# From which tile on the DMA queues transpose the normalised x: tile 3 instead of tile 7

### What does this kernel compute?

```python
u = rmsnorm(h, norm_g) @ w_in
pool_in, pool_gate, c_q, c_kv, k_r, attn_gate = jnp.split(u, SPLIT_POINTS, axis=-1)
pool_out = jax.nn.silu(pool_gate) * pool_mixer(pool_in, pool_w, pool_scale)
q = (rmsnorm(c_q, q_norm_g) @ w_q_b).reshape(B, L, N_HEADS, QK_NOPE + QK_ROPE)
kv = (rmsnorm(c_kv, kv_norm_g) @ w_kv_b).reshape(B, L, N_HEADS, QK_NOPE + V_HEAD)
...
attn = mla_attention(q_nope, q_rope, k_nope, k_rope, v, chunk_id).reshape(B, L, D_ATTN)
attn_out = jax.nn.silu(attn_gate) * attn
mix = jnp.concatenate([pool_out, attn_out], axis=-1) @ w_out
h = h + mix          # then the final rmsnorm, without the meta rows
```

### Which lines change?

Tiles 3 to 6 are transposed by DMA, too. In the written-out list their `xtr` stand right behind their `xs`, and the zero matmuls ahead of `xtr` 3 (ten) and `xtr` 5 (two) are gone. A `lat` of a tile from 3 on waits for the DMA in place of the ScalarE copy.

```diff
-XT_DMA = 7
+XT_DMA = 3
...
-    sq0 gb1 sq1 gb2 rot0 xs0 gb0 load0 xtr0 xs1 sq2 xtr1 xs2 lat0 load1 cn0 xs3 xtr2 sq3 lat1 lat2 sq4 xtr3 rot1
-    cn1 ctr0 cn2 xs4 load2 ctr1 ctr2 wa0 lat3 wa1 load3 xtr4 v02 qr00 qr01 sq5 sq6 lat4 xs5 load4 v00 xtr5 xs6
+    sq0 gb1 sq1 gb2 rot0 xs0 gb0 load0 xtr0 xs1 sq2 xtr1 xs2 lat0 load1 cn0 xs3 xtr2 xtr3 sq3 lat1 lat2 sq4 rot1
+    cn1 ctr0 cn2 xs4 xtr4 load2 ctr1 ctr2 wa0 lat3 wa1 load3 v02 qr00 qr01 sq5 sq6 lat4 xs5 xtr5 load4 v00 xs6
     xtr6 qa01 sq7 lat5 cn3 lat6 ctr3 ga10 cn4 ctr4 ga01 v01 load6 v12 cn5 qa11 ga00 qa00 qr10 ctr5 cn6 pg00 ga11
...
     ("xtr", 0): 8, ("lat", 1): 4, ("v", 1, 0): 2, ("wa", 0): 2, ("ctr", 1): 6, ("lat", 5): 2, ("xtr", 1): 2,
-    ("ga", 0, 0): 4, ("v", 0, 0): 2, ("qr", 1, 0): 2, ("lat", 4): 2, ("lat", 0): 8, ("xtr", 5): 2, ("xtr", 3): 10}
+    ("ga", 0, 0): 4, ("v", 0, 0): 2, ("qr", 1, 0): 2, ("lat", 4): 2, ("lat", 0): 8, }
```

### Where does the old version spend its time?

How to read it: one execution, slowest core, us unless ns; L and a number is a source line. 1 busy time by engine, 2 the same in 40 slices (tenths; PEclk the granted TensorE clock), 3 DMA queues, 4 the chain that set the end, 5 groups by cost and what they waited for, 6 DMA issues and landing times.

```text
span 340.5 us, 8055 instructions; the slowest of 8 cores (336.9 to 340.5 us)
## 1 busy us (share of the span) xinstructions
PE 317.5 (93%) x2378; PEld 200.5 (59%) x2378; DVE 215.9 (63%) x464; ACT 202.9 (60%) x430; POOL 62.4 (18%) x129
## 2 busy tenths in 40 slices
PE   5898799989499999999999999999999999999990
PEld 2354356847356755766676656856677656865650
DVE  1338726799578689767876687465674466056735
ACT  2676763676334684487447756566657557675624
POOL 5554840125002130012001200020000000000002
PEclk9999899999899999999999999999999999999997
DMA  6999999389925935481345041420035002500113
GB/s 137 190 245 193 208 228 185 89 168 242 203 56 179 246 89 154 142 196 21 94 132 163 2 95 64 156 62 2 1 126 156 0 2 85 134 2 1 61 65 123
DMA packets 29227, 39.99 MB, mean 117 GB/s; under 512 B 19553, under 2 KB 20081, under 8 KB 29186
## 3 DMA queue, kind: packets, MB, share of 16 engines
q1 hardware_dynamic: 26594, 31.87, 33.8%
q0 software_dynamic: 2448, 7.08, 13.3%
q10 hardware_dynamic: 144, 0.52, 0.5%
HBM read 33.70 MB, written 8.39 MB: 124 GB/s over the span
## 4 chain that ended last, share of the span: by engine, by line
PE 81%; DMA 5%; ACT 4%; issue 3%; POOL 3%; DVE 2%; DVEq 0%; ACTq 0%; SPq 0%; POOLq 0%
PE bank L625 17%; PE bank L532 15%; PE bank L567 15%; PE bank L645 8%; PE bank L514 8%; PE bank L456 6%; DMA wo<-w_o 4%; PE bank L485 2%; PE bank L496 2%; PE bank L590 2%; DMA xt<-meta 1%; PE bank L425 1%; PE bank L507 1%; ACT sq L683 1%; PE bank L542 1%
## 5 line engine op out<-in xcount | busy, mean ns | idle before, releaser
L758 ACT ACTIVATE pTb<-bank 128x512 bf16<-128x512 f32 x128 | 74.9, 597 | 35.2 <-PE bank L625 32.5
L625 PE MATMUL bank<-qr,keys 128*128 128x512 bf16 (+1 forms) x160 | 54.6, 357 | 0.0
L625 PE MATMUL bank<-qa,keys 128*128 128x512 bf16 (+1 forms) x160 | 54.5, 357 | 0.0
L645 PEld LDWEIGHTS bank<-Vaug,pTb 128*128 128x128 bf16 x512 | 38.6, 98 | 21.2
L645 PE MATMUL bank<-Vaug,pTb 128*128 128x129 bf16 x512 | 48.3, 220 | 0.0
L1037 POOL TENSOR_SCALAR stat<-stat 128x1 f32<-128x1 f32 (+1 forms) x31 | 7.3, 234 | 207.3 <-DVE junk L1015 159.6
L977 DVE TENSOR_TENSOR y<-bank,y 128x512 f32<-128x512 f32 x28 | 19.3, 689 | 23.6 <-PE bank L567 23.6
L567 PE MATMUL bank<-wo,poT 128*128 128x512 bf16 x112 | 29.6, 388 | 3.7 <-DMA wo<-w_o 3.7
L532 PE MATMUL bank<-xnT,wpg 128*128 128x256 bf16 x256 | 29.6, 273 | 0.7 <-DVE qa L868 0.7
L514 PE MATMUL bank<-wag,xnT 128*128 128x512 bf16 x128 | 30.2, 379 | 0.0
L532 PE MATMUL bank<-xnT,wpi 128*128 128x256 bf16 x256 | 29.9, 273 | 0.0
(11 more groups left out here) (121 smaller groups left out, 521.6 us busy)
## 6 DMA issues: line engine op xcount, KB each, us to landing
xt<-x SPq DMA_DIRECT2D x15, 512.0 KB, 7.6
y<-x SPq DMA_DIRECT2D x14, 512.0 KB, 4.2
out<-y SPq DMA_DIRECT2D x14, 512.0 KB, 2.9
rot<-rot_t SPq DMA_DIRECT2D x8, 384.0 KB, 5.0
wo<-w_o POOLq DMA_DIRECT2D x4, 512.0 KB, 12.5
wag<-w_ag POOLq DMA_DIRECT2D x2, 512.0 KB, 8.9
wpg<-w_pg POOLq DMA_DIRECT2D x2, 512.0 KB, 11.1
wpi<-w_pi POOLq DMA_DIRECT2D x2, 512.0 KB, 14.4
```

The costliest lines, as they stand in the source:

```text
L625: ins = e.matmul(s_bank(st)[:, cols], lhsT=keys[:, half, which], rhs=of(q), start=(half == 0 and k == 0), stop=(half == 1), skip_group_che ...
L645: ins = e.matmul(o_ap(p, hp, h, i, 0, 129), lhsT=pt[:, 256 * h + 128 * i:256 * h + 128 * i + 128], rhs=Vaug[:, m, 2 * hp + h, 0:129], star ...
L758: e.activation(out=pt[:, :], in_=s[:, 0:512], func=AF.Exp, scale=SCALE).then_inc(s_ex, 1)
```

### What were the times without the change?

| what | value |
|---|---|
| time, median of 3 (range) | 343.0 us (342.93 to 343.67) |
| the profiled execution's own time | 342.06 us |
| its span, slowest core (core 1) | 340.5 us |
| spans of the 8 cores | 336.9 to 340.5 us |
| TensorE matmuls busy | 317.5 us (93%) |
| VectorE, ScalarE busy | 215.9 us (63%), 202.9 us (60%) |
| share of the DMA engines' span, SyncE and ScalarE queue / GpSimd queue | 33.8% / 13.3% |

### Did it help?

New time over old: 1.0672, so slower.

The changed kernel takes 365.64 us (363.69 to 366.77) against 342.97 us before: ratio 1.0672, 95% interval 1.0631 to 1.0712, so 22.7 us slower. Its profiled execution spans 362.2 us on the slowest core, now core 0.

The account below looks back on a forecast made before the run. The prediction took the start to be bound by when tiles 3 to 6 lie transposed. Tile 3's 2.5 us plus 4.5 us for tiles 5 and 6, minus 1 us, gave 6 us more: 349 us, 80% range 344.5 to 354.5 us.

Parts of the forecast that it names:

- That the start of the kernel is bound by when tiles 3 to 6 lie transposed, not by TensorE's work: Between 22 and 45 us TensorE is not full, so the time when tiles 3 to 6 lie transposed counts.
- Less work on TensorE and ScalarE: Removed transposes, ScalarE copies and twelve zero matmuls at the start; mostly beside waits, so credited with about 1 us.
- That tile 3's product comes 2 to 3 us late: Tile 3's transpose lands near 32 us where its product began at 29.16 us; queries, keys and scaling behind move along.
- That a transpose of tiles 5 and 6 lands about 7 us after its issue: From scaling to products of tiles 5 and 6, the DMA takes about 7 us, TensorE's way about 2: 4 to 5 more.
- That each transpose stands right behind a load of x: Between 25 and 42 us each new transpose follows a load of x on its queue; those take 11.8 us at the median.
- That later waits hardly absorb the delay: The output-weight load holding the chain for 12.97 us is issued behind the latent product at 72.00 us, so moves along.

### Why the direction was right and the size far off

**The main cause.** Forecast were 349 us, in a range of 344.5 to 354.5 us. The kernel became 22.7 us slower (342.97 to 365.64 us) because the transposing DMAs of tiles 4 and 5 now run beside the loads of w_ag and w_pg that GpSimd's queue has in flight in the first 60 us, and the two slow each other down. Tile 4's transpose took 28.1 us to land, and the issue of tile 5's held SyncE's queue for 18.78 us. With the loads of w_ag, w_pg and w_pi left out of both kernels, the transposes landed within 8.2 us and the change cost 7.5 us (347.93 to 355.45 us). So about two thirds, 15 us, are this collision, which the forecast had not in its sum. The 7.5 us that are left lie near the forecast of 6 us more.

**That the start of the kernel is bound by when tiles 3 to 6 lie transposed, not by TensorE's work: right.** The first gate product behind tile 6 started 21.6 us later on core 2, and that core's end came 21.8 us later; on all eight cores the two agree within 2.6 us. Less work on TensorE and ScalarE was credited with 1 us. Taking out the twelve zero matmuls alone left the time unchanged (ratio 0.9998, 0.9962 to 1.0034); what TensorE's transposes and ScalarE's copies gave back, no run shows by itself.

**That tile 3's product comes 2 to 3 us late: right on the slowest cores, less on most.** It started at 31.87 us instead of 29.16 us, core 0 after against core 1 before; core for core it started 0.1 to 3.0 us later. On core 0 it then ran at a granted clock of 0.5, the lower level of 1.2 GHz, after TensorE had been idle for 3.09, 1.01 and 1.02 us, and took 3.14 instead of 1.68 us, which had not been forecast.

**That a transpose of tiles 5 and 6 lands about 7 us after its issue: the step that failed.** The forecast took 3.6 us, the landing in a quiet later stretch, and 11.8 us, the landing of loads of x in the busy stretch, as the two ends. Undisturbed, the estimate was good: with the weight loads held back until tile 6 was through, the transposes landed after 5.8 us at the median, behind the same loads of x. In the real start tile 5's took 23.6 us and tile 6's, by then behind w_ag and w_pg, 6.3 us. Tile 4's took 28.1 us, and its product alone waited 21.78 us; the sum had terms for tile 3 and for tiles 5 and 6, but none for tile 4.

The landing of a load of x was no upper end for a transpose: the transpose stands behind it on the queue, and its own way comes on top. The load ahead of tile 4's transpose landed after 12.1 us (6.0 us with the weight loads held back); from 32 to 40 us only 86 packets under 512 B passed, where the transpose of a tile has 1,056. The transpose landed another 16.4 us later. A plain copy of the same bytes in 256-byte runs, behind a load of x that also took 12.1 us, landed after 20.0 us, 8.3 us behind that load. The engines moved 192 GB/s then and 71 GB/s with the transposes; that difference comes with the transposing. Whether the small packets cost anything of their own is not shown: no run moved these bytes in large packets.

The Trainium skill says on the page "DMA: Bandwidth & Descriptors", section "Queues, rings and completion order", that each DMA engine takes turns between its queues packet by packet, a packet being a group of typically 9 to 17 descriptors. This case cannot test that, since what the profile counts as packets here are pieces of 256 B or some 4 KB. Their counts, 233 to 220 from 32 to 40 us and 779 to 219 from 42 to 58 us, are no equal turns throughout, and the fall to 71 GB/s does not follow from the rule.

**A queue that is held, which the forecast did not have: the second gap.** Loads of x and transposes share SyncE's queue in order. With tile 4's transpose still on its way, the issue of tile 5's took 18.78 us instead of the usual 1.2 us, and the next load of x and tile 6's transpose stood behind it. The prediction had no term for a queue that is held.

**That each transpose stands right behind a load of x: true, and a smaller part of the loss.** With each transpose put ahead of that load, the kernel still took 360.85 us and tile 4 still landed after 26.0 us: some 4 us of the 22.7.

**That later waits hardly absorb the delay: right, though not by the reason given.** Core 0 lost 24.5 us by its first gate product and 23.3 us by the end. The reason was that the load of the output weights is issued later, too, so that the wait for it moves along. It did not: TensorE's wait for these weights, 2.8 and 3.7 us on two cores and none on the others, fell to at most 0.6 us, as the weights landed after 7.8 us at the median instead of 12.5 us.

**The sign that was there.** In the kernel before, two transposes of attention outputs run beside the loads of the output weights (78 to 92 us). They landed after 9.5 us, against 2.8 us at the median of all of their kind. That is the same pair of partners. It would have moved the estimate of 7 us in the right direction, though not beyond the 11.8 us taken as its upper end.

### What carries over to other kernels?

Read a DMA's landing time where the same kinds of transfers run beside it. The landing of the load ahead on the same queue was a lower end for it here, not an upper one: that load took 12.1 us and the transpose behind it 28.1 us. Before work is moved from an engine with idle time to the DMA engines, look at whether that stretch's DMA share is already near 1 and whose loads fill it. Allow for a held queue: here one issue of 18.78 us kept back the next load of x and the next transpose.

### What did the runs show of the hardware?

- Transposing DMAs of SyncE's queue beside weight loads of GpSimd's (float32 in memory, bf16 in the tile) brought the sum of both to 71 GB/s over 16 us with the engines counted as busy (71 to 160 GB/s over the eight cores), where the plain copy beside the same loads kept 192 GB/s (192 to 257). The Trainium skill says on the page "Advanced Engine Details and Errata", section "X-Bar Transpose (TRN2)", that transposing DMAs are as fast as others. With no weight load beside them the landings of 5.8 us do not speak against it; beside them the trace disagrees, with 28.1 us for the transpose and 20.0 us for the plain copy in its place.
- The issue of one transposing DMA on SyncE took 1.2 us as a rule and 18.78 us with an earlier one still in flight beside weight loads (11.6 to 18.8 us over the eight cores). What ends the hold is not shown.
- Why transposing lowers the throughput of both queues, and whether the conversion in the weight loads has a part in it, was not tried and stays open.
